# A two-layer hybrid decoder step on 8 cores: weights staged as fp32, casts spread, norm sums on GpSimd

## Chip, cores, metric

One Trainium2 chip, 8 cores, each running the same program on its own data. The metric is the device time in microseconds of the slowest core.

## Reference

One inference step of a trunk with two layers. The even layer mixes by pooling and RWKV-7, the odd one by gated MLP and RG-LRU; each is followed by a squared-ReLU MLP, and a norm ends the trunk.

```python
# layer 0
h = rmsnorm(x, ev_norm_g);  p = h @ ev_w_in               # 1024 -> 2816
x = x + concat(pool_mixer(p[..., :256]), rwkv7_mixer(p[..., 256:])) @ ev_w_out
hf = rmsnorm(x, ff_norm_g[0])
x = x + square(relu(hf @ ff_w1[0])) @ ff_w2[0]             # 1024 -> 4096 -> 1024
# layer 1
h = rmsnorm(x, od_norm_g);  q = h @ od_w_in               # 1024 -> 2048
x = x + concat(gmlp_mixer(q[..., :1024]), rglru_mixer(q[..., 1024:])) @ od_w_out
hf = rmsnorm(x, ff_norm_g[1])
x = x + square(relu(hf @ ff_w1[1])) @ ff_w2[1]
y = rmsnorm(x, final_norm_g)
# rmsnorm(x, g) = x * rsqrt(mean(x*x, -1) + eps) * g, in fp32
```

The recurrent states are carried and given back too.

## The kernel before

A core takes one prompt of 2048 tokens and 64 sample tokens. In the even layer the prompt goes through in 16 chunks of 128 tokens, and the sample is a seventeenth. The steps of a chunk have names: `norm` (`n1` to `n3`, whose last step writes `hb` on VectorE, L434), `prep` (the projection `ev` on TensorE, L450, then gates, keys and pooling), `main` (`turn`, the transposes of L790; `bc`; the inverse `p0` and `lv`; `x`, `ho`, `u`, `h`, and `q1`, VectorE's two reductions L1255 and `cen` L1262 that read the PSUM banks O0 and O1) and a tail (`q2` to `q5`, and the output projection `eo`). `even_steps` (L1386) writes the order of all engines: the main steps of a chunk, with the prep of the next chunk and the tail of the last one spread between them. Each engine walks the same list of steps.

Weights reach TensorE as bf16 tiles of 512 KB from a scratch copy `wbf` in HBM, through six SBUF buffers `WB`, by SyncE's queue in the order of their use (`sp_weights`, L326). The copy is made on the chip: GpSimd issues DMAs from fp32 to bf16, DRAM to DRAM (`pool_cast`, L310). 15 of them stand at the start of its program, 11 for `ev_w_in` and 4 for `ev_w_out`; then each step `slot`, at the start of a chunk's main part, issues seven more, until 91 are issued. A tile's load waits for its cast and for the last reader of its buffer. The constants are loaded by the same queue of SyncE in front of the first chunk's weights.

The eight PSUM banks rotate in the order in which TensorE takes them (`Banks`); the matmuls wait for the reader of the bank that is next.

The MLPs work on three blocks of tokens (`FBS`), each as two halves of 384 (in the last block 288) tokens. `f1` (L1983) makes 32 column tiles of 128, which ScalarE (L2018) and VectorE (L2031) turn into `ac`; `f2` (L2005) sums them into eight tiles, and VectorE adds each to `xall`. The norm ahead of a block: ScalarE squares eight tiles (`act_norm`, L1578) into two buffers, TensorE sums each with a matmul against ones (`pe_norm`, L1598), ScalarE forms the reciprocal root, and VectorE writes `hf` (L1605). This stands between `f1` and `f2` of the block before; in the second MLP the final norm of the block before stands there too.

The odd mixer runs in rounds (`odd_rounds`): block B is finished, N is projected, L is normed. In a round TensorE sums the squares `osq` (L1633) of L with eight matmuls (`pe_on2`, L1642) ahead of the four projections of N (`xr`, `gv`, `gu`, `gt`; L1687 and L1698); GpSimd then multiplies by the gain (L1657) and VectorE by the root (L1665).

## Time and profile before

| | |
|---|---|
| median of 3 runs | 3099.31 us |
| the three runs | 3099.31, 3320.53, 3090.18 us |
| the profiled execution | 3084.27 us |
| its span, slowest core | 3082.7 us (cores 2989.6 to 3082.7) |
| granted TensorE clock, core 0 | 0.901 |
| busy share | TensorE 84%, VectorE 44%, ScalarE 35%, GpSimd 22% |

The profile is of the slowest core, core 0. Busy times overlap between engines. The clock is the share of TensorE's full speed that was granted: 1.0 is 2.4 GHz and 0.5 is 1.2 GHz, and a mean between them tells how long each was held. In the trace the mixer of the first chunk begins at 138.3 us; each chunk's main part begins with its first transposes L790; the first MLP runs from 1621 to 2115, the odd mixer to 2508, the second MLP from 2531 to 3059, the final norm of the last block to the end.

### The profile page before, as it was taken

How to read it: one execution, taken by the hardware profiler on the slowest of the kernel's cores; microseconds unless marked ns; L12 is line 12 of the kernel's file. 1: busy time of each engine (PE TensorE's matmuls, PEld its weight loads, DVE VectorE, ACT ScalarE, POOL GpSimd, SP SyncE). 2: the span in 40 equal slices, each digit the busy share in tenths (PEclk: the TensorE clock that was granted, in tenths of full speed). 3: DMA queues.
4: the chain of work that ended last, by engine and by line, in shares of the span. 5: the costliest groups of instructions: out<-in, count | busy, mean ns of one | idle time of the engine just before them, and what ended most of it. 6: DMA issues, size and time to landing. Idle time of an engine off the chain costs nothing.

```text
span 3082.7 us, 59375 instructions; the slowest of 8 cores (2989.6 to 3082.7 us)
## 1 busy us (share of the span) xinstructions
PE 2587.5 (84%) x21608; PEld 2081.8 (68%) x21608; DVE 1358.5 (44%) x2372; ACT 1087.5 (35%) x2449; POOL 680.7 (22%) x659
## 2 busy tenths in 40 slices
PE   0568779888899899898969999997777779998998
PEld 0467678777888888888845565676666645564666
DVE  0445545455556666666133223133555653133141
ACT  0345434454545555555123112021343333123031
POOL 1432333233434333334020000001343410000000
...
GB/s 113 181 109 158 164 110 94 127 165 165 165 123 183 167 133 117 118 114 70 113 160 127 78 101 83 110 132 146 136 133 122 166 138 103 76 103 103 103 130 106
DMA packets 117416, 388.81 MB, mean 126 GB/s; under 512 B 13920, under 2 KB 38816, under 8 KB 115424
## 3 DMA queue, kind: packets, MB, share of 16 engines
...
## 4 chain that ended last, share of the span: by engine, by line
PE 60%; DMA 9%; DVE 8%; issue 7%; ACT 6%; POOL 5%; SPq 3%; DVEq 0%; ACTq 0%; POOLq 0%
PE psb L1983 15%; PE psb L2005 15%; DMA WB<-bf_ev_w_in 9%; PE psb L450 4%; PE psb L904 3%; PE psb L1598 3%; PE psb L911 3%; SPq L2222 2%; PE psb L790 2%; PE psb L1337 2%; DVE XC L1830 2%; ACT Q L925 2%; PE psb L1642 1%; PE psb L605 1%; PE psb L1097 1%
## 5 line engine op out<-in xcount | busy, mean ns | idle before, releaser
L1983 PE MATMUL psb<-hf,WB 128*128 128x384 bf16 (+1 forms) x3072 | 464.4, 315 | 14.7 <-DMA WB<-bf_ff_w 8.8
L2005 PE MATMUL psb<-ac,WB 128*128 128x384 bf16 (+1 forms) x3072 | 459.9, 313 | 0.1
L1983 PEld LDWEIGHTS psb<-hf,WB 128*128 128x128 bf16 x3072 | 302.1, 98 | 177.0 <-issue 21.5
L2005 PEld LDWEIGHTS psb<-ac,WB 128*128 128x128 bf16 x3072 | 300.4, 98 | 159.7 <-issue 1.1
L2018 ACT ACTIVATE rl<-psb 128x384 f32<-128x384 f32 (+1 forms) x384 | 157.4, 461 | 650.8 <-PE psb L1983 650.8
L2031 DVE TENSOR_TENSOR ac<-rl 128x384 bf16<-128x384 f32 (+1 forms) x384 | 184.7, 522 | 287.6 <-ACT rl L2018 287.2
L450 PE MATMUL psb<-hb,WB 128*128 128x128 bf16 (+1 forms) x2992 | 203.4, 231 | 99.4 <-DMA WB<-bf_ev_w_in 95.6
L946 DVE TENSOR_TENSOR Q<-Q,psb 128x256 fp32r<-128x256 f32 (+1 forms) x432 | 174.6, 446 | 213.2 <-ACT Q L925 142.8
L450 PEld LDWEIGHTS psb<-hb,WB 128*128 128x128 bf16 x2992 | 185.9, 105 | 110.1 <-issue 109.1
L904 PE MATMUL psb<-Q,P 128*128 128x256 f32 (+1 forms) x1152 | 219.7, 314 | 30.9 <-DVE Q L946 29.5
L2040 DVE TENSOR_TENSOR xall<-xall,psb 128x384 f32<-128x384 f32 (+1 forms) x96 | 45.8, 518 | 388.8 <-PE psb L2005 388.8
L926 ACT ACTIVATE P<-psb 128x512 fp32r<-128x512 f32 x288 | 192.7, 674 | 30.1 <-PE psb L911 30.0
L904 PEld LDWEIGHTS psb<-Q,P 128*128 128x128 f32 x1152 | 173.9, 209 | 39.3 <-issue 36.4
L911 PE MATMUL psb<-P,Q 128*128 128x128 f32 x1152 | 184.2, 286 | 4.6 <-DVE Q L946 4.5
L925 ACT ACTIVATE Q<-psb 128x256 fp32r<-128x256 f32 (+1 forms) x432 | 173.2, 494 | 36.5 <-PE psb L911 34.8
L911 PEld LDWEIGHTS psb<-P,Q 128*128 128x128 f32 x1152 | 168.8, 209 | 7.8 <-issue 7.2
L463 ACT ACTIVATE RAW<-psb 128x512 f32<-128x512 f32 (+2 forms) x85 | 50.7, 596 | 264.0 <-PE psb L450 264.0
L1598 PE MATMUL psb<-sq,c_ones 128*128 128x384 f32 (+1 forms) x288 | 114.1, 525 | 35.0 <-ACT sq L1578 32.0
L2200 POOL MEMSET ECp<- 128x12 f32 x1 | 0.1, 110 | 526.8 <-PE psb L2005 526.8
L1598 PEld LDWEIGHTS psb<-sq,c_ones 128*128 128x128 f32 x288 | 50.8, 208 | 95.9 <-issue 91.4
L1578 ACT ACTIVATE sq<-xall 128x384 f32<-128x384 f32 (+1 forms) x144 | 69.3, 494 | 129.8 <-PE psb L1598 102.7
L862 POOL TENSOR_TENSOR Q<-Q,c_ident 128x512 fp32r<-128x512 f32 x48 | 61.1, 1273 | 201.4 <-DVE Q L846 201.4
(272 smaller groups left out, 4367.3 us busy)
## 6 DMA issues: line engine op xcount, KB each, us to landing
WB<-bf_ff_w SPq DMA_DIRECT2D x192, 512.0 KB, 3.2
WB<-bf_ev_w_in SPq DMA_DIRECT2D x187, 512.0 KB, 6.5
WB<-bf_od_w_in SPq DMA_DIRECT2D x72, 512.0 KB, 4.3
WB<-bf_ev_w_out SPq DMA_DIRECT2D x68, 512.0 KB, 10.5
bf_ff_w<-ff_w POOLq DMA_DIRECT2D x64, 512.0 KB, 17.1
WB<-bf_od_w_out SPq DMA_DIRECT2D x36, 512.0 KB, 5.0
xb<-xin SPq DMA_DIRECT2D x16, 512.0 KB, 3.5
xscr<-xb SPq DMA_DIRECT2D x16, 512.0 KB, 2.9
```

The lines of the kernel that those rows point to most:

```text
L450: x = P.e.matmul(ps[:, (2 * a + mi) * n:(2 * a + mi + 1) * n], w[:, k * 256 + mi * 128:k * 256 + mi * 128 + 128], t(hb, ch, k), start=k == ...
L904: x = P.e.matmul(ps[:, (h - h0) * w:(h - h0 + 1) * w], Pb[g][:, h * 128:h * 128 + 128], Q[g][:, h * 256 + c0:h * 256 + c0 + w], start=True ...
L911: x = P.e.matmul(ps[:, h * 128:(h + 1) * 128], Q[g][:, h * 256:h * 256 + 128], Pb[g][:, h * 128:h * 128 + 128], start=True, stop=True)
L925: A.e.activation(out=q4(g, 0)[:, h0:h1, :], in_=src, func=AF.Copy).then_inc(*inc("lvt", p, i, g, *(() if b == len(hs) - 1 else (0,))))
L926: A.e.activation(out=Pb[g][:, :], in_=banks.of("lP", p, i, g)[:, :], func=AF.Copy).then_inc(*inc("lvp", p, i, g))
L946: V.e.tensor_tensor(out=dst, in0=dst.bitcast(F32), in1=src, op=ALU.add).then_inc(*inc("lvT", p, i, g, *(() if b == len(hs) - 1 else (0,))))
L1578: A.e.activation(out=sq[k % 2][:, 0:n], in_=src(k), func=AF.Square).then_inc(*inc("sq", key, k))
L1598: P.e.matmul(ps[:, 0:n], ones[:, :], sq[k % 2][:, 0:n], start=k == 0, stop=k == 7).then_inc(*inc("ssum", key, k))
L1983: x = P.e.matmul(p[:, 0:n], w[:, k * 256 + c % 2 * 128:k * 256 + c % 2 * 128 + 128], hft(k, t0, n), start=k == 0, stop=k == 7)
L2005: x = P.e.matmul(p[:, 0:n], w[:, k * 128:k * 128 + 128], act_of(c, t0, n), start=c == 0, stop=c == 31)
L2018: A.e.activation(out=rl[h][:, 0:n], in_=banks.of("f1", l, c, t0)[:, 0:n], func=AF.Relu).then_inc(*inc("rl", l, c, t0))
L2031: V.e.tensor_tensor(out=act_of(c, t0, n), in0=rl[h][:, 0:n], in1=rl[h][:, 0:n], op=ALU.mult).then_inc(*inc("ac", l, c, t0))
```

## The change

Weights of the first chunk: SyncE loads the 11 fp32 tiles of `ev_w_in` into four staging buffers (`WSTG`, over buffers that `bc`, `p0` and `lv` use later), ScalarE rounds the even ones and VectorE the odd ones into `WB` (steps `wc`), and SyncE stores them to `wbf`, from where later chunks load. The `bc` of chunk 0 waits for the last rounding.

Casts: four of `ev_w_out` in the prep of chunk 0; then one at `ev 4` and one at `gg 0` of each prep of chunks 1 to 16; the other 44 in the first MLP, 15 for a block, each behind a matmul group of TensorE.

Banks: TensorE takes the two banks of `u` right after `x`, before those of `ho`, so that the first bank of the next `turn` is one that `u` releases. On VectorE `q1` stands ahead of `n3`.

MLP norms: GpSimd squares and sums the eight tiles into `pq`, two halves interleaved (30 instructions), and TensorE has one matmul a half; only the first block of the first MLP keeps the old way. The second MLP's first norm is summed in the odd rounds 3 to 6 of B. `f1` waits for `hf` tile by tile.

Odd norm: GpSimd adds `osq` in three halvings, TensorE has one matmul between the projections `gv` and `gu`, and `act_ln4` stands ahead of `act_on2`.

Order of loads and the end: six more tiles are sent ahead of the sample's store, and six ahead of the odd layer's constants; the final norm is stored in two halves of four tiles, with a buffer of its own (`yl`) for the last half.

GpSimd's order around the start of a chunk before, where the casts of a slot stand (L862 is `p0`'s helper, L482 the token shift, L692 the pooling):

```order
L426 TENSOR_TENSOR sqb<-xb_67,c_pcols 128x1024
L313 DMA bf_ff_w<-ff_w 16x16384 x7
L862 TENSOR_TENSOR Q_88<-Q_88,c_ident 128x4x128
L482 TENSOR_TENSOR TA<-RAW 128x256
L862 TENSOR_TENSOR Q_89<-Q_89,c_ident 128x4x128
L862 TENSOR_TENSOR Q_90<-Q_90,c_ident 128x4x128
L692 TENSOR_TENSOR S_116<-EP 128x2x142
L694 TENSOR_TENSOR S_117<-S_116 128x2x140
L696 TENSOR_TENSOR S_116<-S_117 128x136
```

and now, in the prep of a chunk:

```order
L524 TENSOR_TENSOR TB<-RAW 128x768
L524 TENSOR_TENSOR TA<-RAW 128x768
L631 TENSOR_TENSOR AR_73<-Kb,c_pcols 128x768
L314 DMA bf_ff_w<-ff_w 16x16384
L524 TENSOR_TENSOR TB<-RAW 128x768
L314 DMA bf_ff_w<-ff_w 16x16384
L725 COPY PCc_82<-E1p 128x6
L453 TENSOR_TENSOR sqb<-sqb 128x512
L453 TENSOR_TENSOR sqb<-sqb 128x256
```

The seven casts in a row became one before and one after a token shift.

VectorE's order at the end of a chunk's main part before (L1166 and L1169 update the state, L434 is `n3`, L1255 and L1262 are `q1`, L809 copies the turned tiles):

```order
L668 TENSOR_TENSOR Kb<-Kb,LP 128x768
L1166 TENSOR_TENSOR Hp_101<-Hp_100,psb 128x384
L1169 TENSOR_TENSOR Hp_101<-Hp_101,PCc_81 128x384
L434 TENSOR_TENSOR hb<-sqb,rsb 128x1024
L1255 TENSOR_REDUCE s_98<-psb 128x6 x2
L1262 SCALAR_TENSOR_TENSOR cen<-s_98,psb 128x6x64 x2
L809 COPY VT<-psb 128x256
L809 COPY BT<-psb 128x256
```

and now (L476 is `n3`, L1304 and L1311 are `q1`):

```order
L710 TENSOR_TENSOR Kb<-Kb,LP 128x768
L1215 TENSOR_TENSOR Hp_105<-Hp_104,psb 128x384
L1218 TENSOR_TENSOR Hp_105<-Hp_105,PCc_81 128x384
L1304 TENSOR_REDUCE s_102<-psb 128x6 x2
L1311 SCALAR_TENSOR_TENSOR cen<-s_102,psb 128x6x64 x2
L476 TENSOR_TENSOR hb<-sqb,rsb 128x1024
L851 COPY VT<-psb 128x256
L851 COPY BT<-psb 128x256
```

`hb` went behind `cen`.

TensorE's order between `f1` (L1983) and `f2` (L2005) of the second MLP's middle block before; 16 matmuls of 288 columns are the next block's norm, 16 of 384 the final norm of the first:

```order
L1983 MATMUL psb<-hf_133,WB_62 128x384 x32
L1598 MATMUL psb<-sq_128,c_ones 128x288
L1598 MATMUL psb<-sq_129,c_ones 128x288
...
L1598 MATMUL psb<-sq_129,c_ones 128x288
L1598 MATMUL psb<-sq_128,c_ones 128x384
L1598 MATMUL psb<-sq_129,c_ones 128x384
...
L1598 MATMUL psb<-sq_129,c_ones 128x384
L2005 MATMUL psb<-ac,WB_63 128x384 x32
```

and now (L2086 is `f1`, L2106 `f2`, L1677 the sum):

```order
L2086 MATMUL psb<-hf_140,WB_61 128x384 x32
L2086 MATMUL psb<-hf_140,WB_62 128x384 x32
L1677 MATMUL psb<-pq_134,c_ones 128x288
L1677 MATMUL psb<-pq_135,c_ones 128x288
L1677 MATMUL psb<-pq_134,c_ones 128x384
L1677 MATMUL psb<-pq_135,c_ones 128x384
L2106 MATMUL psb<-ac,WB_63 128x384 x32
L2106 MATMUL psb<-ac,WB_64 128x384 x32
```

32 matmuls became four. GpSimd's order there, with the semaphores that each waits for (`ssum` is TensorE's sum of an earlier norm in the same buffers, here that of the next block):

```order
L1667 TENSOR_TENSOR pt<-xall_180 128x288 [waits pqs]
L1669 TENSOR_TENSOR pq_135<-pq_135,pt 128x288 [waits pq]
L1664 TENSOR_TENSOR pq_134<-xall_178 128x384 [waits xf,ssum]
L1664 TENSOR_TENSOR pq_135<-xall_178 128x384 [waits xf,ssum]
L1667 TENSOR_TENSOR pt<-xall_178 128x384 [waits xf,pqs]
L1669 TENSOR_TENSOR pq_134<-pq_134,pt 128x384 [waits pq]
L1667 TENSOR_TENSOR pt<-xall_178 128x384 [waits xf,pqs]
```

The first squares of the final norm stand behind the sums of the next block and wait for TensorE to have read them.

```diff
-    casts = [("ev_w_in", (10, 0), "cast_e0"), ...
+    casts = [("ev_w_out", range(4), "cast_eo"), ("ff_w1", range(16), "cast_f0"), ...
...
+    NST = 11
+    def sp_stage(Y, u):
...
+        if u >= 4:
+            Y.wait_ge(*at("wc_v" if u % 2 else "wc_a", u - 4))
+        Y.e.dma_start(out=WSTG[u % 4][:, :], in_=dr[nm][i]).then_inc(*dma("wst%d" % (u % 4), u))
+    def sp_stage_out(Y, u):
...
+        Y.wait_ge(*at("wc_v" if u % 2 else "wc_a", u))
+        Y.e.dma_start(out=wbf[nm][i], in_=WB[u % NWS][:, :]).then_inc(*dma("wsv%d" % (u % NWS), u))
...
+    def act_wc(A, u):
+        if u % 2 == 0:
+            wc_ready(A, u)
+            A.e.activation(out=WB[u % NWS][:, :], in_=WSTG[u % 4][:, :], func=AF.Copy).then_inc(*inc("wc_a", u))
...
     def dve_bc(V, ch, g):
         if p:
             V.wait_ge(*at("O", p - 1))
+        else:
+            V.wait_ge(*at("wc_a", NST - 1))
...
+    def pe_u_banks(P, ch):
+        for b in range(2):
+            for f in banks.free():
+                P.wait_ge(*f)
+            banks.use(("U", ch.pos, b), (sig("u_v" if b else "u_a"), (ch.pos,)))
...
-        return [s for s in st + [("x", ch), ("ho", ch), ("u", ch), n[1], ("h", ch), n[2], ("q1", ch)] if s]
+        return [s for s in st + [("x", ch), ("ho", ch), ("u", ch), n[1], ("h", ch), ("q1", ch), n[2]] if s]
...
         elif u == "ev" and a[0] == 4:
             pool_kkq(G, ch)
+            if ch.pos:
+                pool_cast(G, 2 + 2 * ch.pos, 3 + 2 * ch.pos)
         elif u == "gg" and a[0] == 0:
             pool_sh(G, ch, "v")
+            if ch.pos == 0:
+                G.wait_ge(*at("wst2", 10))
+                pool_cast(G, 0, 4)
+            else:
+                pool_cast(G, 3 + 2 * ch.pos, 4 + 2 * ch.pos)
...
-        elif u == "slot":
-            pool_cast(G, 15 + 7 * ch.pos, 15 + 7 * ch.pos + 7)
...
+    def pool_norm(G, nm, hs, k, ready):
+        for h, (t0, n) in enumerate(hs):
+            key, before = norm_row(nm, hs, h)
...
+            if k == 0:
+                if before:
+                    G.wait_ge(*at("ssum", before, 7))
+                G.e.tensor_tensor(out=pq[h][:, 0:n], in0=x, in1=x, op=ALU.mult).then_inc(*inc("pqs", key, 0))
+                continue
...
+            G.e.tensor_tensor(out=pt[:, 0:n], in0=x, in1=x, op=ALU.mult).then_inc(*inc("pq", key, k))
+            G.wait_ge(*at("pq", key, k))
+            G.e.tensor_tensor(out=pq[h][:, 0:n], in0=pq[h][:, 0:n], in1=pt[:, 0:n], op=ALU.add).then_inc(*inc("pqs", key, k))
+    def pe_norm_sum(P, nm, hs):
+        for h, (t0, n) in enumerate(hs):
...
+            P.wait_ge(*at("pqs", (nm, t0), 7))
+            P.e.matmul(ps[:, 0:n], ones[:, :], pq[h][:, 0:n], start=True, stop=True).then_inc(*inc("ssum", (nm, t0), 7))
...
-        for k in range(8):
-            x = P.e.matmul(ps[:, 0:n], ones[:, :], osq[:, k * n:(k + 1) * n], start=k == 0, stop=k == 7)
-        x.then_inc(*inc("onss", b))
+        P.e.matmul(ps[:, 0:n], ones[:, :], osq[:, 0:n], start=True, stop=True).then_inc(*inc("onss", b))
+    def pool_on1(G, B):
+        b, n = B.b, B.n
+        for i, k in enumerate((4, 2, 1)):
+            G.wait_ge(*(at("onad", b, i - 1) if i else at("onsq", b)))
+            G.e.tensor_tensor(out=osq[:, 0:k * n], in0=osq[:, 0:k * n], in1=osq[:, k * n:2 * k * n], op=ALU.add).then_inc(*inc("onad", b, i))
...
+    def pool_ffn(G, l):
+        for i, hs in enumerate(FBS):
+            if i + 1 < len(FBS):
+                for k in range(8):
+                    pool_norm(G, "f%d" % l, FBS[i + 1], k, f1_ready if l else f0_ready)
+            if l and i:
+                for k in range(8):
+                    pool_norm(G, "y", FBS[i - 1], k, y_ready)
+            if l == 0:
+                for j in range(15):
+                    G.wait_ge(*(at("f1", 0, 4 * j, hs[1][0]) if j < 8 else at("f2", 0, j - 8, 1, hs[1][0])))
+                    pool_cast(G, POOL_CASTS + 15 * i + j, POOL_CASTS + 15 * i + j + 1)
...
-            if L:
-                pe_on2(P, L)
-            if N:
-                for nm in ("xr", "gv", "gu", "gt"):
+            for nm in ("xr", "gv", "gu", "gt"):
+                if N:
                     pe_oi(P, N, nm)
+                if L and nm == "gv":
+                    pe_on2(P, L)
...
-        pool_cast(G, 0, 15)
...
+            if B and 3 <= B.b < 7:
+                for k in (2 * B.b - 6, 2 * B.b - 5):
+                    pool_norm(G, "f1", FBS[0], k, f1_ready)
+        pool_ffn(G, 1)
...
+        for u in range(4):
+            sp_stage(Y, u)
         sp_x(Y, order[1])
+        for u in range(NST):
+            sp_stage_out(Y, u)
+            if u + 4 < NST:
+                sp_stage(Y, u + 4)
...
+        sp_weights(Y, sent + 4 + NWS)
         sp_eo(Y, sample)
...
+        sp_weights(Y, last_in - 12 * 9 + NWS)
         for nm in LATE_COLS:
```

## Rows read from the trace of the kernel before

**Rows 1.** The page's part 4: shares of the chain by engine, whole span.

```profile
PE 60%; DMA 9%; DVE 8%; issue 7%; ACT 6%; POOL 5%; SPq 3%; DVEq 0%; ACTq 0%; POOLq 0%
```

**Rows 2.** Waits of TensorE, whole span: total us, times, longest us.

```profile
PE psb L450 <- DMA WB<-bf_ev_w_in: 95.6, 23, 17.1
...
PE psb L790 <- DVE cen L1262: 33.8, 15, 2.5
```

**Rows 3.** Busy us: PE, PEld, DVE, ACT, POOL; PEclk, DMA, GB/s; first MLP.

```profile
1621.00:2115.00 494.00, 485.12 (x3136) 312.42 (x3136) 130.50 (x272) 97.60 (x233) 0.27 (x3) 0.99 0.29 101
```

**Rows 4.** The same view, four chunks of the even stage.

```profile
138.30:232.60 94.30, 68.14 (x661) 62.93 (x660) 44.49 (x78) 39.10 (x91) 34.63 (x40) 0.81 0.56 107
...
522.00:621.20 99.20, 86.47 (x731) 80.70 (x731) 48.32 (x83) 41.96 (x98) 31.57 (x33) 0.74 0.51 128
...
887.20:963.10 75.90, 69.35 (x731) 64.63 (x731) 49.35 (x83) 41.73 (x98) 31.82 (x33) 0.93 0.60 166
...
1338.70:1411.30 72.60, 66.99 (x730) 63.06 (x730) 47.22 (x83) 41.17 (x98) 29.65 (x30) 0.96 0.34 121
```

**Rows 5.** DMA, 0:100 us: GB/s in slices; packets, MB, share of engines.

```profile
GB/s 0 221 226 82 135 95 121 136 81 189 27 173 40 189 27 176 40 176 53 173 108 108 149 68 109 120 136 81 149 68 52 197 332 289 317 275 368 347 320 166
...
q0 software_dynamic: 480, 7.87, 70.4%
```

**Rows 6.** Timeline 0:150 us: start, us, instruction [idle before <- releaser].

```profile
85.86 1.28 ACT L2120 ACT_TABLE_LOAD   x1 [85.86 <-DMA c_rk_bd<-rk_bd]
...
94.68 1.23 DVE L434 TENSOR_TENSOR hb<-sqb,rsb 128x1024 bf16<-128x1024 f32 x1 [6.66 <-POOL sqb L426]
...
115.86 1.07 PE L450 MATMUL psb<-hb,WB 128*128 128x128 bf16 x16
```

**Rows 7.** DMA issues, 409:515, then 1112:1188: count, KB, median us to landing.

```profile
WB<-bf_ev_w_out SPq DMA_DIRECT2D x4, 512.0 KB, 26.8
...
WB<-bf_ev_w_out SPq DMA_DIRECT2D x4, 512.0 KB, 4.1
```

**Rows 8.** Timeline, entry of the first MLP.

```profile
1621.36 4.96 PE L1983 MATMUL psb<-hf,WB 128*128 128x384 bf16 x15 [8.82 <-DMA WB<-bf_ff_w]
```

**Rows 9.** TensorE in the MLPs' gaps and the end; PEclk, DMA, GB/s.

```profile
2978.20:2996.60 18.40, 14.83 (x41) 0.91 0.31 108
3059.20:3082.70 23.50, 11.24 (x34) 0.76 0.28 100
2800.40:2832.30 31.90, 23.20 (x64) 0.95 0.14 51
2616.40:2633.80 17.40, 13.72 (x32) 0.90 0.09 30
1707.60:1724.00 16.40, 12.48 (x33) 1.00 0.09 32
1890.60:1905.70 15.10, 10.95 (x33) 0.89 0.09 35
```

**Rows 10.** GpSimd's groups, shapes apart: busy us, mean ns | idle before.

```profile
L1752 POOL TENSOR_TENSOR Mx<-Vn 128x512 f32<-128x512 f32 x16 | 16.3, 1038 | 2.9 <-DVE Vn L1739 1.9
...
L692 POOL TENSOR_TENSOR S<-EP 128x284 f32<-128x284 f32 x16 | 10.6, 660 | 0.0
```

**Rows 11.** Timeline of one odd round.

```profile
2287.78 1.91 ACT L1633 ACTIVATE osq<-xall 128x2048 f32<-128x2048 f32 x1 [17.50 <-DVE ohb L1665]
...
2289.83 5.24 PE L1642 MATMUL psb<-osq,c_ones 128*128 128x256 f32 x16 [7.25 <-ACT osq L1633]
...
2301.90 7.15 PE L1698 MATMUL psb<-ohb,WB 128*128 128x256 bf16 x64
```

**Rows 12.** Timeline, entry of the second MLP.

```profile
2508.61 6.48 PE L1598 MATMUL psb<-sq,c_ones 128*128 128x384 f32 x16
```

**Rows 13.** Groups by line: busy us, mean ns | idle before.

```profile
L2031 DVE TENSOR_TENSOR ac<-rl 128x384 bf16<-128x384 f32 (+1 forms) x384 | 184.7, 522 | 287.6 <-ACT rl L2018 287.2 <-issue 0.4
...
L668 DVE TENSOR_TENSOR Kb<-Kb,LP 128x768 f32<-128x768 f32 (+1 forms) x17 | 37.4, 2198 | 0.0
```

More of the change, by code:

```diff
@@ L233, in _build @@
     inv = top[0]
+    WSTG = [sb("WSTG%d" % i, 2048, at=inv - 18432 + 8192 * i) for i in range(4)]
     Q = [sb("Q%d" % i, 1024, F32R) for i in range(3)]
@@ L266, in _build @@
     sq = [sb("sq%d" % i, 384) for i in range(2)]
+    pq, pt = [sb("pq%d" % i, 384) for i in range(2)], sb("pt", 384)
     rs = sb("rs", 384)
@@ L333, in sp_weights @@
                 Y.wait_ge(*at(plan[u - NWS][2], *plan[u - NWS][3]))
-            Y.wait_ge(*at(cast_of[nm, i], "all"))
+            if u - NWS < NST:
+                Y.wait_ge(*at("wsv%d" % (u % NWS), u - NWS))
+            if nm == "ev_w_in":
+                first = [plan[v][1] for v in range(NST)].index(i)
+                Y.wait_ge(*at("wsv%d" % (first % NWS), first))
+            else:
+                Y.wait_ge(*at(cast_of[nm, i], "all"))
             Y.e.dma_start(out=WB[u % NWS][:, :], in_=wbf[nm][i]).then_inc(*dma("WB%d" % (u % NWS), u))
@@ L837, in dve_bc @@
             V.wait_ge(*at("O", p - 1))
+        else:
+            V.wait_ge(*at("wc_a", NST - 1))
         for e in range(2):
@@ L1091, in pe_u @@
         for b, h0, h1 in ((0, 0, 8), (1, 8, 12)):
-            for f in banks.free():
-                P.wait_ge(*f)
-            ps = banks.use(("U", p, b), (sig("u_v" if b else "u_a"), (p,)))
+            ps = banks.of("U", p, b)
             for h in range(h0, h1):
@@ L1386, in even_steps @@
     def even_steps():
-        st = steps_norm(order[0]) + steps_prep(order[0]) + steps_norm(order[1])
+        st = steps_norm(order[0]) + [("wc", u) for u in range(NWS)]
+        for x in steps_prep(order[0]):
+            st.append(x)
+            if x[0] == "ev" and x[2] < 3:
+                st += [("wc", u) for u in range(NWS + 2 * x[2], min(NWS + 2 * x[2] + 2, NST))]
+        st += steps_norm(order[1])
         for s, ch in enumerate(order):
@@ L2058, in act_final, with ybuf @@
         for t0, n in hs:
-            act_norm(A, ("y", t0), lambda k: xt(k, t0, n), n, lambda k: mlp_done(1, k, t0, n))
+            act_norm_rs(A, ("y", t0), n)
+    def ybuf(t0):
+        return yl if t0 == FHS[-1][0] else yn
     def dve_final(V, hs):
@@ L2063, in dve_final @@
             i = FHS.index((t0, n))
-            dve_norm(V, ("y", t0), lambda k: xt(k, t0, n), lambda k: yn[:, k * 384:k * 384 + n], "fin_g", n, [("yst", (FHS[i - 1][0],))] if i else [("gv_out", ())])
+            if i == 0:
+                free = [("gv_out", ())]
+            elif t0 == FHS[-1][0]:
+                free = [("f1", (1, 31, FHS[-1][0])), ("f1", (1, 31, FHS[-2][0]))]
+            else:
+                free = [("yst", (FHS[i - 1][0], 1))]
+            dve_norm(V, ("y", t0), lambda k: xt(k, t0, n), lambda k: ybuf(t0)[:, k * 384:k * 384 + n], "fin_g", n, free)
     def sp_final(Y, hs):
         for t0, n in hs:
-            Y.wait_ge(*at("nrm", ("y", t0), 7))
-            Y.e.dma_start(out=dr["y"][:, :, t0:t0 + n].rearrange("k p c -> p k c"), in_=v3(yn, 8, 384)[:, :, 0:n]).then_inc(*dma("yst", t0))
+            for j in range(2):
+                Y.wait_ge(*at("nrm", ("y", t0), 4 * j + 3))
+                Y.e.dma_start(out=dr["y"][4 * j:4 * j + 4, :, t0:t0 + n].rearrange("k p c -> p k c"), in_=v3(ybuf(t0), 4, 384, 1536 * j)[:, :, 0:n]).then_inc(*dma("yst", t0, j))
     oblocks = [Blk(b, 256, 1, b == NBLK - 1) for b in range(NBLK)] + [Blk(NBLK, NS, SB, True)]
@@ L2109, in pe @@
         pe_oo(P, oblocks[NBLK])
[L2110 to L2111 removed]
+        pe_norm_sum(P, "f1", FBS[0])
         pe_ffn(P, 1)
[L2113 to L2114 removed]
+        pe_norm_sum(P, "y", FBS[2])
     def act(e):
@@ L2125, in act @@
         mixer_over(A)
-        act_ffn_norm(A, 0, FBS[0])
+        for t0, n in FBS[0]:
+            act_norm(A, ("f0", t0), lambda k: xt(k, t0, n), n, lambda k: f0_ready(k, t0, n))
         act_ffn(A, 0)
@@ L2216, in pool @@
                 pool_ln2(G, N)
+            if B and 3 <= B.b < 7:
+                for k in (2 * B.b - 6, 2 * B.b - 5):
+                    pool_norm(G, "f1", FBS[0], k, f1_ready)
+        pool_ffn(G, 1)
+        for k in range(8):
+            pool_norm(G, "y", FBS[2], k, y_ready)
     def sp(e):
```

81 lines of the change are left out of this document (56 added, 25 removed).

## The prediction

> **What bounds the kernel now.** I read the chain of waits first. It gives TensorE 60% of the span, and the wait of the even stage's first projection for its weight tiles is its largest entry that is not matmul work [rows 1]. The list of what TensorE waited for says how often: 95.6 us in 23 waits of the matmuls of L450 for the tiles `bf_ev_w_in`, and 33.8 us in 15 waits of the transposes L790 for VectorE's `cen` [rows 2]. Third come the busy times by stretch. Inside the first MLP TensorE is busy 485 of 494 us, so nothing is to be had there except at its edges and between token blocks [rows 3]. Fourth, the even stage chunk by chunk: the chunk that begins at 138.3 us takes 94.3, the one at 522.0 takes 99.2, and those from 887.2 us on take about 75 at a granted clock of 0.93 to 0.96 against 0.74 [rows 4]. The reader is to see that the early chunks do the same work as the late ones and lose some 20 us each, and that this has two parts: a wait for weights, and the lower granted clock in which TensorE works for a long stretch afterwards (busy 86.5 us instead of 67 to 69 for the same 730 matmuls).
>
> **Start: -51 us.** 15 casts fill 70.4% of the 16 DMA engines' first 100 us [rows 5]; the constants, queued beside them, land at 85.86, the first `hb` is written at 94.68 and the last projection matmul of chunk 0 runs at 115.86 [rows 6]. Now GpSimd issues none of these. The constants (some 2 MB by the sizes in the code, ahead of the staged tiles) should land near 14 us and `hb` 10 us later (94.68 + 1.23 - 85.86), at 24. SyncE's four staging loads, then one load per rounded tile, need 11 MB, and 5.5 MB of stores run between them. The late slices of those 100 us move 275 to 368 GB/s, so I take 0.32 MB a microsecond: 12.5 MB are left at 23 us, the last tile is in at 62, rounded at 64.5 and used at 66. That is 51 before 116.9 (-35 if the stores go first in the queues, -60 if loads run at 368). The rounding itself, 11 casts of 128x2048 on ScalarE and VectorE, is hidden by the loads, since the engines have nothing else yet.
>
> **Chunks 0 to 7: -149 us.** Before, GpSimd issues 7 casts at the start of each chunk; now one at each of two places. A chunk of the even stage had its four `bf_ev_w_out` tiles in 26.8 us (median from issue to landing) in a window with casts and in 4.1 us in one without [rows 7]. Fifteen casts are 480 packets and 70.4 us of all 16 engines, so each is 32 packets, two for each engine, of 4.7 us together; seven stand in each engine's way with up to 33 us, a single one with 4.7. Against 4.7 us stand six buffers of weights ahead. So I give these eight chunks the 74.9 us of the seven after 887.2 (524.1 us to 1411.3) instead of their 748.9: -149. The first of those seven still has seven casts and takes 75.9 us, so the number does not demand that casts cost nothing. Ends: -165 if the early ones run at the 72.6 us of the fastest, -100 if the waits go and a third of the slow clock stays.
> The DMA packets bear on a rule: the Trainium skill (DMA: Bandwidth & Descriptors, "Queues, rings and completion order") says that each engine alternates between the queues that have work, switching at packet boundaries. The landing times here agree, 26.8 against 4.1 us; by it seven casts delay a load by up to seven pairs of turns and one cast by one, which supports the sum and changes no term.
>
> **Bank order and earlier group statistics: -30 us.** `q1` (the two reductions and `cen`) moves ahead of `hb` on VectorE, and a turn's first PSUM bank is one that `u` releases, not one that `cen` releases. The 15 waits of L790 for `cen`, 33.8 us, should go [rows 2]; late next is `O0`, needed only by the `B` turn, some 2.5 us later, so I keep 4 us. `hb` now comes four instructions later on VectorE; the projection that reads it follows the next chunk's first transposes, and the two reductions with their `cen` take about 2.4 us, so it may be late by that much at most. Ends 0 (the chain behind is as late) and -40.
>
> **First MLP's entry: -4.** Its first tiles are sent before the sample chunk's store; TensorE waited 8.82 us for one [rows 8], but the norm path is as late within some 4 us. Ends 0 and -10.
>
> **Gaps between token blocks: -28 in the first MLP, -27.5 in the second.** Between `f1` and `f2` TensorE did 16 or 32 fp32 matmuls at the pace of ScalarE's squares: 16.4 and 15.1 us in the first MLP, 17.4, 31.9 and 18.4 in the second [rows 9]. Afterwards each pair of halves has two matmuls, for which I take 1.7 us (16, each recorded as two passes, were busy 12.48 us, so two take 1.6). GpSimd's sums need 30 operations. Its 128x284 takes 0.66 us and its 128x512 1.04 [rows 10], so 128x384 takes 0.83 and a pair of halves 25 us, hidden by `f1`'s 86 us: 16.4 + 15.1 - 3.4 = 28 and 17.4 + 18.4 - 3.4 = 32.4 gained. The middle gap is another matter. GpSimd's first square for the final norm waits until TensorE has summed the buffers of the norm before, and TensorE does that after the last `f1` matmul and then waits for the final norm's eight squares: 25 us back to back, 30 with the waits between them, 2 us for the four matmuls. That is 33 against 31.9, and TensorE, idle now where it had 23.2 us of matmuls, loses 4 us of clock behind it: +5. Sum -27.5. Ends: -45 where GpSimd is as quick as back to back, -10 where VectorE delays it.
>
> **Odd mixer: +15.** In a round TensorE waits 7.25 us for `osq`, then sums 5.24 us [rows 11], then GpSimd's gain and the rest follow. Now GpSimd makes three adds (two, one and half a 128x512: 3.7 us) and TensorE one matmul, but behind the first 64 projection matmuls, 7.15 us [rows 11]. Before: `osq` at 2289.7, sum at 2295.1. After: adds done at 2293.7, projection done at 2295.0 (2287.8 + 7.15), sum at 2295.7. So +0.6 a round for eight rounds, and in four rounds GpSimd also has eight operations of the second MLP's norm (6.6 us), of which I put 2.3 on the chain. 5 + 9 = 14, and 1 for the late constants, now behind six tiles. Ends 0 and +35.
>
> **Second MLP's entry: -12.** The norm of its first block is summed inside the odd mixer, so ScalarE's squares and the two trains of eight matmuls (6.48 us [rows 12]) go from the entry. Ends 0 and -18.
>
> **End: -6.5.** Of 23.5 us behind the last `f2` [rows 9] the squares run eight at a time now beside `f2`'s last groups, and the last store is half as large. Ends 0 and -10.
>
> **VectorE beside GpSimd: +5.** GpSimd now works beside VectorE in the MLPs, where it did nothing. What that can cost shows in the even stage: VectorE's L668, which starts beside GpSimd's L426, takes 2.20 us for 128x768, while L2031 takes 0.52 for half as many elements with GpSimd idle, 1.04 for as many [rows 13]. L2031 comes twice in `f1`'s 2.7 us a column tile (86.2 / 32), so it has 1.66 us of slack in each. Ends 0 and +40; I take +5, nearest to the slack.
> The Trainium skill (SBUF — State Buffer, "SBUF: two separate sides") speaks against the change here: one port pair is locked for a whole instruction by either of the two engines. L668's excess of 1.16 us agrees with it. By strict turns a column tile takes 2 x (0.52 + 0.83) = 2.7 us, no longer than now, so by that the term would be near 0; where VectorE loses twice running it is R2.
>
> **Sum.** -51 - 149 - 30 - 4 - 28 - 27.5 + 15 - 12 - 6.5 + 5 = -288. From the profiled execution's 3084.3 that is 2796. The median of the runs is 15 us higher; I put half of it on the sum: **2803 us**.
>
> **Rivals.**
> R1, the casts' toll is moved, not removed: eight chunks with 56 casts lost 149 us, 2.66 for each; 32 casts in the even stage and 44 in the first MLP at that price are +202, so 3005. For it: casts cost bandwidth wherever they are. Against: the chunk at 887.2 took 75.9 us with seven casts [rows 4].
> R2, GpSimd starves VectorE: two GpSimd operations for each of VectorE's, so a column tile takes 2 x (0.52 + 2 x 0.83) = 4.4 us instead of 2.7; 30 operations are 7.5 tiles, +12.5 us for each of five pairs: +62, so 2865. For it: L668 takes more than twice its time [rows 13]. Against: a lost turn there is one, not two.
> R3, better: all fifteen chunks go as the one at 1338.7 did, 72.6 us with its `cen` wait, and lose that too: 15 x 2.3 = 34 more, and the middle gap of the second MLP at 23 us another 10: 2759. For it: nothing but DMA differs between that chunk and an early one. Against: the one at 887.2 took 75.9 at a lower clock [rows 4].
> R4, slower: one short weight wait stays in every chunk, because casts now come twice in each of 16 chunks, and the clock falls behind each, as in the chunk at 522.0 (99.2 us, 0.74). Then 15 x 99.2 = 1488 against 1273, +215, the -30 goes, and the other terms are -109: 3190. It decides from 92 us a chunk. Against: one cast is 4.7 us of queue.
>
> **Chances.** Forecast 0.72 (its own range 2770 to 2845), R1 0.08, R2 0.12, R3 0.05, R4 0.03. A measurement of this kernel tells about 2% from no change; 3037 is that bound below the median of 3099, and only R4 lies above, or R1 with the smaller terms lost: faster 0.95, same 0.03, slower 0.02. The range 2725 to 2895 takes in R2 and R3 and the open ends of the start, the early chunks and the odd mixer; R1 and R4 stay out, some 0.11.
>
> **What would show it.** Right: the last L450 of chunk 0 near 66 us; chunks from the first at 70 to 78 us with a granted clock over 0.9; L450's waits for tiles under 20 us; no L790 wait for `cen`; gaps of 2 us between `f1` and `f2`, and one of some 33 us in the middle of the second MLP in which TensorE waits for GpSimd. Wrong: a chunk of over 85 us, VectorE's L2031 line (its successor) with long idle behind GpSimd, or odd rounds over 47 us.

## The result and the profile after

The changed kernel takes 2974.86 us in the median of four runs (2919.71 to 3153.83; a fifth, not in the median, took 2916.81) beside 3094.74 for the kernel before, and the ratio is 0.946, with a 95% interval of 0.940 to 0.953. It is faster by 165 us between the two profiled executions (3084.27 and 2919.71), where 288 were forecast, and it lies outside the range of 2725 to 2895. (The ratios here leave out runs in which one die held a lower clock; the medians contain them.)

Page of the kernel after, slowest core (core 5): span, busy time, and TensorE's granted clock in 40 slices.

```profile
span 2918.2 us, 59026 instructions; the slowest of 8 cores (2867.4 to 2918.2 us)
...
PE 2516.8 (86%) x21258; PEld 2046.8 (70%) x21258; DVE 1405.0 (48%) x2377; ACT 1038.4 (36%) x2327; POOL 939.7 (32%) x915
...
PEclk7887997999797889976689999998888879997999
```

TensorE's share rose from 84% to 86%, but its clock still has slices at 7, and at 6 in the last chunks. The list of TensorE's waits of the same core (total us, times, longest) answers to [rows 2]:

```profile
PE psb L1901 <- POOL Vn L1888: 70.3, 8, 10.4
...
PE psb L1677 <- POOL pq L1669: 33.3, 4, 29.9
...
PE psb L948 <- DVE Q L990: 29.7, 18, 2.0
...
PE psb L2086 <- DVE hf L1704: 19.0, 16, 10.1
...
PE psb L492 <- ACT WB L353: 11.7, 3, 5.5
...
PE psb L492 <- DVE WB L358: 8.5, 3, 3.9
...
PE psb L832 <- DVE cen L1311: 7.8, 10, 0.9
```

No wait for `bf_ev_w_in` is among them, and `cen` costs 7.8 us instead of 33.8: of the two waits that the change was to remove, one is gone and the other is down to a quarter. The chunks of the even stage (PE, PEld, DVE, ACT, POOL busy, then clock, DMA share and GB/s), against [rows 4]:

```profile
93.27:174.45 81.18, 78.26 (x661) 73.24 (x661) 41.91 (x74) 38.41 (x89) 28.93 (x28) 0.76 0.43 101
...
261.54:335.31 73.77, 69.41 (x732) 64.39 (x731) 48.21 (x81) 41.63 (x98) 29.39 (x28) 0.93 0.53 137
...
409.89:497.28 87.39, 82.13 (x733) 76.66 (x731) 48.23 (x84) 41.75 (x98) 30.10 (x28) 0.79 0.36 116
497.28:566.34 69.06, 64.66 (x733) 60.47 (x731) 48.07 (x81) 41.42 (x98) 29.38 (x28) 1.00 0.46 146
```

With no wait for weights in either, one chunk takes 69 us and the one before it 87, for the same 733 matmuls. The clock makes the difference: 1.00 against 0.79. Between the chunks' first transposes the 15 chunks take 1185.6 us (79.0 each; 1273.0 before), seven of them with a stretch of 34 to 38 us at 1.2 GHz. Those seven take 86.2 us in the mean, the other eight 72.8. Below is such a stretch in the chunk at 409.9 and the same place in the next (start and end, length, PE busy, clock, DMA share, GB/s):

```profile
452.00:456.00 4.00, 2.09 (x19) 1.00 0.26 87
456.00:460.00 4.00, 4.00 (x24) 0.56 1.21 369
...
464.00:488.00 24.00, 24.00 (x153) 0.50 0.01 1
...
492.00:496.00 4.00, 4.00 (x46) 0.74 0.01 2
540.00:544.00 4.00, 2.09 (x18) 1.00 1.06 247
544.00:548.00 4.00, 4.00 (x33) 1.00 0.02 4
548.00:564.00 16.00, 16.00 (x198) 1.00 0.00 1
```

The timeline of TensorE at that place:

```profile
453.26 0.48 PE L948 MATMUL psb<-Q,P 128*128 128x256 f32 x2
455.65 0.47 PE L948 MATMUL psb<-Q,P 128*128 128x256 f32 x2 [1.91 <-DVE Q L990]
...
466.55 5.38 PE L1097 MATMUL psb<-VT,G 128*128 128x64 f32 x24
...
476.10 5.38 PE L1186 MATMUL psb<-VT,G 128*128 128x64 f32 x24
...
553.52 2.89 PE L1186 MATMUL psb<-VT,G 128*128 128x64 f32 x24
```

The reader is to see that TensorE is busy 2.09 us of four in both chunks (it waits 1.91 us for VectorE's `Q`, in the last levels of the inverse), that the clock falls at 456 in one and not in the other, and that it stays at half until some 494 although TensorE is busy all that time: mostly with the fp32 matmuls of 64 columns of `x`, `ho` and `u`, which take 5.38 us for 24 at 1.2 GHz and 2.89 at 2.4. It rises only as the chunk ends.

The clock's records in the traces of all eight cores show what separates a short stretch from a long one. TensorE has this wait, of over 1.7 us, in 108 chunks, and beside 87 of them the clock falls. How long it stays down goes with the moment of the fall, counted from the end of the wait: from 0.2 us before to 0.55 us behind it, 10 us (30 times); 0.6 to 1.33 us behind it, 34 to 38 us (36 times); 1.35 to 2.2 us behind it, 7 us (21 times). A short stretch is over about as `x` begins; a long one lasts through `x`, `ho` and `u`. The kernel before had this wait and these three bands too.

The gaps in the MLPs and the end, against [rows 9]:

```profile
1579.20:1580.50 1.30, 1.30 (x6) 1.00 0.01 3
1746.90:1747.90 1.00, 1.00 (x6) 1.00 0.00 0
2488.20:2489.60 1.40, 1.40 (x7) 1.00 0.22 29
2655.90:2690.50 34.60, 4.18 (x10) 0.58 0.05 15
2837.30:2838.60 1.30, 1.30 (x7) 1.00 0.15 32
2901.20:2918.20 17.00, 2.86 (x7) 0.58 0.38 139
```

What TensorE waits for in the longest, by the timeline:

```profile
2687.02 1.62 PE L1677 MATMUL psb<-pq,c_ones 128*128 128x384 f32 x2 [29.93 <-POOL pq L1669]
```

All gaps between `f1` and `f2` are down to 1.0 to 1.4 us but the middle one of the second MLP, where TensorE waits 29.93 us for GpSimd.

### The profile page after: what moved, and what is told of

The parts are those of the page before. It is cut to its first block, busy times and chain, and to the rows that moved or that the text cites. A ratio compares the mean times of both kernels' runs of the same rounds, so it can differ in the third digit from the quotient of the medians.

```text
span 2918.2 us, 59026 instructions; the slowest of 8 cores (2867.4 to 2918.2 us)
## 1 busy us (share of the span) xinstructions
PE 2516.8 (86%) x21258; PEld 2046.8 (70%) x21258; DVE 1405.0 (48%) x2377; ACT 1038.4 (36%) x2327; POOL 939.7 (32%) x915
## 4 chain that ended last, share of the span: by engine, by line
PE 74%; DVE 7%; POOL 5%; issue 5%; ACT 5%; DMA 2%; SPq 0%; DVEq 0%; POOLq 0%; ACTq 0%
PE psb L2106 16%; PE psb L2086 16%; PE psb L492 5%; PE psb L948 4%; PE psb L955 3%; PE psb L871 3%; PE psb L1386 2%; PE psb L1097 2%; PE psb L1146 2%; PE psb L1186 2%; ACT Q L969 2%; PE psb L1206 2%; DVE XC L1933 2%; PE psb L2046 1%; PE psb L647 1%
## 5 line engine op out<-in xcount | busy, mean ns | idle before, releaser
L2086 PE MATMUL psb<-hf,WB 128*128 128x384 bf16 (+1 forms) x3072 | 469.8, 316 | 19.0 <-DVE hf L1704 19.0
L2106 PE MATMUL psb<-ac,WB 128*128 128x384 bf16 (+1 forms) x3072 | 460.1, 313 | 0.0
L2086 PEld LDWEIGHTS psb<-hf,WB 128*128 128x128 bf16 x3072 | 301.0, 98 | 187.7 <-issue 33.2
L2106 PEld LDWEIGHTS psb<-ac,WB 128*128 128x128 bf16 x3072 | 301.0, 98 | 159.7 <-issue 2.3
L2132 DVE TENSOR_TENSOR ac<-rl 128x384 bf16<-128x384 f32 (+1 forms) x384 | 199.8, 561 | 264.4 <-ACT rl L2119 264.1
L948 PE MATMUL psb<-Q,P 128*128 128x256 f32 (+1 forms) x1152 | 218.4, 312 | 31.1 <-DVE Q L990 29.7
L492 PE MATMUL psb<-hb,WB 128*128 128x128 bf16 (+1 forms) x2992 | 187.7, 222 | 26.4 <-ACT WB L353 11.7
L948 PEld LDWEIGHTS psb<-Q,P 128*128 128x128 f32 x1152 | 172.5, 207 | 39.6 <-issue 36.8
L492 PEld LDWEIGHTS psb<-hb,WB 128*128 128x128 bf16 x2992 | 171.0, 100 | 36.7 <-issue 36.7
L1801 PE MATMUL psb<-ohb,WB 128*128 128x256 bf16 (+1 forms) x864 | 107.0, 291 | 65.8 <-DVE xall L2054 34.1
L1801 PEld LDWEIGHTS psb<-ohb,WB 128*128 128x128 bf16 x864 | 85.8, 107 | 88.2 <-issue 69.8
L314 POOL DMA_DIRECT2D bf_ff_w<-ff_w x64 | 32.8, 512 | 275.4 <-PE psb L2106 157.9
L1664 POOL TENSOR_TENSOR pq<-xall 128x384 f32<-128x384 f32 (+1 forms) x16 | 13.6, 868 | 333.5 <-PE psb L1677 217.7
L1667 POOL TENSOR_TENSOR pt<-xall 128x384 f32<-128x384 f32 (+1 forms) x112 | 91.9, 821 | 88.6 <-DVE xall L2141 74.7
```

What stands on the lines that cost most here:

```text
L492: x = P.e.matmul(ps[:, (2 * a + mi) * n:(2 * a + mi + 1) * n], w[:, k * 256 + mi * 128:k * 256 + mi * 128 + 128], t(hb, ch, k), start=k == ...
L948: x = P.e.matmul(ps[:, (h - h0) * w:(h - h0 + 1) * w], Pb[g][:, h * 128:h * 128 + 128], Q[g][:, h * 256 + c0:h * 256 + c0 + w], start=True ...
L1667: G.e.tensor_tensor(out=pt[:, 0:n], in0=x, in1=x, op=ALU.mult).then_inc(*inc("pq", key, k))
L1801: x = P.e.matmul(ps[:, mi * n:(mi + 1) * n], w[:, k * 256 + mi * 128:k * 256 + mi * 128 + 128], ohb[:, k * n:(k + 1) * n], start=k == 0, s ...
L2086: x = P.e.matmul(p[:, 0:n], w[:, k * 256 + c % 2 * 128:k * 256 + c % 2 * 128 + 128], hft(k, t0, n), start=k == 0, stop=k == 7)
L2106: x = P.e.matmul(p[:, 0:n], w[:, k * 128:k * 128 + 128], act_of(c, t0, n), start=c == 0, stop=c == 31)
```

## The experiments

"Mean chunk" is the time from the first transposes of a chunk to those of the next, over 15 chunks and the 8 cores' traces. It is 82.3 us before and 76.9 after. Each ratio is against the kernel before, on the same chip. The runs e1 to e4, e5 to e8, e9 to e11 and e12 are from four chips; across these groups the ratios and the chunks compare better than the times in us.

| run | ratio (95%) | mean chunk, us |
|---|---|---|
| after | 0.946 (0.940 to 0.953) | 76.9 |
| e1_bank_old | 0.930 (0.920 to 0.939) | 75.7 |
| e2_slot_casts | 0.978 (0.970 to 0.986) | 84.2 |
| e3_on2_y | 0.927 (0.918 to 0.937) | 77.5 |
| e4_fill | 0.937 (0.931 to 0.943) | 77.9 |
| e5_b3_bank_old | 0.920 (0.912 to 0.928) | 76.1 |
| e6_b3_q1_first | 0.922 (0.916 to 0.929) | 75.7 |
| e7_b3_eo_late | 0.914 (0.907 to 0.922) | 75.0 |
| e8_b3_lv_fill | 0.901 (0.894 to 0.909) | 73.2 |
| e9_fill_bank_old | 0.917 (0.911 to 0.924) | 76.0 |
| e10_fill_one | 0.917 (0.904 to 0.929) | 75.1 |
| e11_fill_norm_mid | 0.902 (0.893 to 0.911) | 73.3 |
| e12_fill_slot_casts | none | 82.8 (cores 4 to 7) |

**e1_bank_old: the old bank order.**

```diff
-            pe_u_banks(P, ch)
...
-        return [... ("h", ch), ("q1", ch), n[2]] if s]
+        return [... ("h", ch), n[2], ("q1", ch)] if s]
```

> The changed kernel without its bank order (banks of u taken late again) and with n3 ahead of q1 on VectorE. Theory A (the missing gain of the even stage is TensorE's granted clock: 7 of 15 chunks of the slowest core hold 32 to 38 us at 1.2 GHz, which no wait explains): the L790-like wait for cen returns, 2.4 us a chunk, but the sum of the 15 chunks (1185.6 us in the changed kernel) moves by how many long half-clock stretches remain, between -60 and +60 us. Theory B (bank order is worth what was predicted, 2 us a chunk): every chunk is 2 to 3 us longer, +30 to +40 us in all, and the number of half-clock stretches stays.

The waits for `cen` came back (33.3 us in 15 waits), and the kernel became faster: 2880 to 2888 us beside 2917 to 2933. On its core 0, behind the first chunk, those of some 74 and 76 us alternate, with one of 88.5, where the changed kernel has chunks of 69 to 87. Theory B is out: the part that the forecast had at -30 us made the changed kernel slower. The clock does not fall less often here: it also falls at the turn now, 110 times on the eight cores, for 3 to 7 us. But of the 65 falls behind the wait for `Q` 54 come over 1.5 us behind it, in the band of 7 us, and six in the band of 34 to 38 us. That this kernel's falls land there is, as far as the runs show, luck.

**e2_slot_casts: seven casts in a row again.**

```diff
     ... (the casts in the preps and in the first MLP taken out)
+        elif u == "slot":
+            pool_cast(G, 4 + 7 * ch.pos, 11 + 7 * ch.pos)
```

> The changed kernel with its casts back at the start of each chunk's main part, seven in a row (chunks 0 to 10), and none in the first MLP. If the removed waits for weights came from seven casts in a row, the first projection waits for tiles again for 60 to 100 us in chunks 0 to 10, and the even stage is 60 to 130 us longer. Rival (the casts' toll is moved, or the waits came from the 15 starting casts alone): no waits come back, the even stage stays within 20 us and the first MLP is up to 20 us shorter.

TensorE waits for weights again (total, times, longest):

```profile
PE psb L492 <- DMA WB<-bf_ev_w_in: 121.1, 19, 19.1
```

Chunks take 84.2 us instead of 76.9, and the kernel about 110 more (3029 to 3045 us beside 2917 to 2933). Casts in a row make the waits; R1 is out.

**e3_on2_y: two edits in later stages.**

```diff
-                if L and nm == "gv":
+                if L and nm == "xr":
...
+    def pqb(nm):
+        return sq if nm == "y" else pq
```

> Two edits in separate stages. The norm sum of the odd rounds stands behind the projection xr instead of gv: if TensorE's projections ahead of it (at 1.2 GHz after their wait) hold it up, a round goes from 47.8 to 44.5 us, -26 us in eight rounds; rival: GpSimd's three adds end the wait, then nothing changes. The final norm sums in buffers of its own (sq): if GpSimd's wait for TensorE's reading of the shared ones makes the gap in the middle block of the second MLP, it goes from 34.6 to about 3 us, -31; rival: GpSimd cannot do 60 operations beside f1, the gap stays over 15 us. Together -57 us by the first readings.

The middle gap is gone. What stands there now is all busy, at full clock:

```profile
2643.30:2645.60 2.30, 2.30 (x10) 1.00 0.39 100
```

The odd rounds went only half the way: those without norm operations of the second MLP take 44.5 us (2007.1, 2051.6, 2096.4, 2141.0 are the starts of the norm's matmul) instead of 47.7, those with them 47 to 50. The odd mixer as a whole gained 11 us, not 26. In the changed kernel the projections ahead of the norm matmul start after a wait of 5.95 us (timeline of TensorE in one round, and its clock in two stretches of it):

```profile
2096.58 6.15 PE L1801 MATMUL psb<-ohb,WB 128*128 128x256 bf16 x32 [5.95 <-DVE xall L2054]
...
2106.07 0.60 PE L1740 MATMUL psb<-osq,c_ones 128*128 128x256 f32 x2
```

```profile
2096.00:2100.00 4.00, 3.42 (x17) 0.50 0.00 0
...
2104.00:2108.00 4.00, 4.00 (x37) 1.00 0.80 259
```

The 64 projection matmuls took from 2096.6 to 2106.1, 9.5 us, where the forecast had 7.15. And GpSimd, late with the eight operations, holds up the next adds.

**e4_fill: denser matmuls in x, ho and u.**

```diff
+    def pe_fill(P, ps):
+        for i in range(5):
+            P.e.matmul(ps[:, :], C["ident"][:, 0:64].bitcast(BF16), C["m2_p"][:, :].bitcast(BF16), start=True, stop=True)
```

> The changed kernel with five more bf16 matmuls of 128x512 on constants, whose results are overwritten, at the start of each of x, ho and u in all 16 chunks (about 1.1 us for five at full clock, 3.2 us a chunk). Theory A (the clock falls because of what TensorE does in x, ho and u, and denser matmuls there hold it): the long half-clock stretches go or become short, the 15 chunks take 70 to 74 us each, 1050 to 1110 us instead of 1185.6, so -75 to -135. Rival (the fall does not depend on what runs there): the stretches stay and the kernel is 40 to 60 us longer.

Behind the first, chunks take 72.7 to 84.3 us, and half-clock stretches are 7 to 24 us, none longer; the mean, 77.9, holds some 3.2 us of added work, and the kernel, at 2907 to 2910 us, gains little. So what runs there shortens the stretch, but does not prevent it.

**e5_b3_bank_old and e6_b3_q1_first: e3 with the old bank order, with and without the earlier q1.**

```diff
-            pe_u_banks(P, ch)
```

> Both edits of the run e3_on2_y and the old bank order with n3 ahead of q1, as in the run e1_bank_old. If the edits lie in separate stages and add up: 2880 less about 55 us, so 2815 to 2835, chunks of 74 to 76 us. Rival (the shorter odd and MLP stages do not add to a shorter even stage): over 2860.

> The edits of e3_on2_y with the old bank order alone (q1 stays ahead of n3). Theory: the wait of the first transposes for cen (2.4 us before) shrinks to 1 to 1.5 us since q1 comes sooner; if it is the missing wait at the turn that shifts the chunks so that long half-clock stretches come in half of them, a small wait leaves some of them: mean chunk 74 to 78 us. If q1 ahead of n3 is what matters, it looks like the changed kernel: 76 to 79 us.

e5 took 2846 to 2864 us, beside 2873 to 2878 for e3 and 2880 to 2888 for e1, so the edits add only in part. In e5 the waits for `cen` are 33.9 us, with no to two chunks over 83 us behind the first on a core; in e6, with 15.8 us of them, chunks of 70 to 75 us stand beside two to seven of 86 to 87 on each core, and the kernel takes as long (2849 to 2865). So half the wait gives more long stretches (31 on the eight cores for 11) and shorter chunks between them, and the sum is the same.

**e7_b3_eo_late: real dense work ahead of x.**

```diff
-                sides.append((steps_tail(order[s - 1]), 0.0, 0.4))
+                sides.append((steps_tail(order[s - 1]), 0.0, 0.4 if ch.sample else 0.85))
```

> The edits of e3_on2_y, with the bank order of the changed kernel, and the output projection of the chunk before (64 dense bf16 matmuls, 3.7 us) moved from the first third of a chunk to just ahead of x. Theory A (the clock falls near the end of the inverse, where TensorE waits and its matmuls are small, and stays down through x, ho and u because nothing dense runs there): long stretches become rarer, mean chunk 70 to 74 us, total 2790 to 2850. Rival (the fall comes as before, a few us earlier or later): mean 76 to 79 us, total 2870 to 2890.

The kernel took 2831 to 2834 us, 40 less than e3. No chunk behind the first is over 80 us on any core, but few are near 70 either: most take 74 to 77. The clock falls behind the wait for `Q` in 111 of 120 chunks, but stays down for over 14 us only twice, where e3 has 43 such stretches: Theory A holds for what lets it rise again. TensorE waits longer for `Q` in the inverse now (43.8 us in 18 waits of L948 for 29.7 after), which accounts for one part of that; the rest was not followed up.

**e8_b3_lv_fill: denser matmuls at the end of the inverse.**

```diff
+        if i in (5, 6):
+            for f in banks.free():
+                P.wait_ge(*f)
+            for j in range(2):
+                P.e.matmul(psb[banks.i % 8][:, :], C["ident"][:, 0:64].bitcast(BF16), C["m2_p"][:, :].bitcast(BF16), start=True, stop=True)
```

> The edits of e3_on2_y and two more bf16 matmuls of 128x512 on constants (0.43 us at full clock, results overwritten) ahead of each of the last six level steps of the inverse, 2.6 us a chunk, part of it in waits of TensorE. Theory A: the fall of the clock near the end of the inverse goes or comes later, mean chunk 71 to 74 us. Rival (the fall is set by x, ho and u alone): long stretches stay in 4 to 7 of 15 chunks and the mean is 78 to 81 us.

Every chunk but the first takes 72.5 to 74.6 us, on all cores (one takes 76.1), with the 12 added matmuls in it, and the kernel 2785 us in its fastest runs. The rival is out, and the size of Theory A is right. But the added matmuls do not fill TensorE's wait for `Q`; they stand behind it. The waits are as they were, and the clock still falls there (core 5: waits, the timeline of TensorE, and the clock in three stretches, the last one in `x`, `ho` and `u`):

```profile
PE psb L953 <- DVE Q L995: 29.8, 19, 2.0
```

```profile
353.84 0.47 PE L953 MATMUL psb<-Q,P 128*128 128x256 f32 x2 [1.90 <-DVE Q L995]
...
354.65 0.61 PE L937 MATMUL psb<-c_m_p,c_ident 128*128 128x512 bf16 x2
```

```profile
352.00:356.00 4.00, 2.16 (x16) 0.95 1.13 211
356.00:360.00 4.00, 4.00 (x21) 0.62 0.43 65
364.00:376.00 12.00, 12.00 (x143) 1.00 0.01 2
```

Of 112 chunks with this wait 62 have a fall, where the changed kernel has 87 of 108, and in all 62 the clock is back within 7 us, before `x`. So the added matmuls shorten the stretch; they do not prevent the fall. A rival would be that they only shift the moment of the fall. Against it: e8, e9 and e11 have 27 falls at 0.6 to 1.33 us behind the wait, the band that gave 34 to 38 us 36 times out of 36 in the changed kernel, and none of the 27 lasts 7 us.

**e9_fill_bank_old: what the bank order is worth without long stretches.**

```diff
     ... (the added matmuls as in e8)
-            pe_u_banks(P, ch)
...
-        return [... ("h", ch), ("q1", ch), n[2]] if s]
+        return [... ("h", ch), n[2], ("q1", ch)] if s]
```

> The filled inverse of e8_b3_lv_fill (12 more bf16 matmuls a chunk) with the old bank order and n3 ahead of q1. With the clock held, the bank order and the earlier q1 should be worth what was predicted for them, about 2 us a chunk: chunks of 75 to 76 us instead of 73.2, the kernel 25 to 45 us slower than e8 (2810 to 2830). Rival (the bank order is worth nothing by itself, its wait only moves): within 10 us of e8.

Chunks take 76.0 us against 73.2, and the kernel 2832 to 2836 us against 2785; the waits for `cen` are back:

```profile
PE psb L832 <- DVE cen L1318: 34.6, 15, 2.4
```

Fifteen times 2.7 us are 41 us, where the forecast had 30. The waits themselves are 25 of them (34.6 less the 9.9 of e8). With them the clock falls at the turn too, 109 times on the eight cores for under 4 us each, which e8 does not have; that is enough for the rest. The forecast's 30 counted the waits alone.

**e10_fill_one: half the filling.**

```diff
-            for j in range(2):
+            for j in range(1):
```

> As e8_b3_lv_fill with one extra matmul instead of two ahead of each of the last six level steps. If half the filling still holds the clock, chunks take 71 to 72.5 us, the kernel 2755 to 2775. If it does not, long half-clock stretches come back in some chunks: mean 74 to 77 us, 2800 to 2850.

Most chunks without a fall take 70.7 to 71.6 us, but up to four in 15 on a core take 90 again. Half is not enough.

**e11_fill_norm_mid: GpSimd's norm operations in its own idle time.**

```diff
+                if 4 <= B.b < 8:
+                    pool_norm(G, "f1", FBS[0], 2 * B.b - 8, f1_ready)
                 pool_ln6(G, B)
...
+                if 4 <= B.b < 8:
+                    pool_norm(G, "f1", FBS[0], 2 * B.b - 7, f1_ready)
                 pool_gm(G, B)
```

> As e8_b3_lv_fill, with GpSimd's eight norm operations of an odd round moved from its end into two idle stretches of GpSimd in the middle (one k ahead of Vn, one ahead of oym; rounds 4 to 7 instead of 3 to 6). If they hold up the next round's adds, as the rounds of 48 to 50 us beside the 44.5 of the others suggest, four rounds lose 3 to 5 us each: -10 to -18 us against e8. Rival (they delay Vn instead): no change.

Its first sum for the second MLP stands at 2275.5 us instead of 2282.1: 6.6 us, less than expected. Three of four runs take 2774 to 2783 us, but the ratio, 0.902, does not tell it from e8 with 0.901; cores lie close together:

```profile
core 1: 2766.3 us, clock 0.937
core 2: 2776.5 us, clock 0.934
```

**e12_fill_slot_casts: seven casts in a row in the kernel of e11.**

```diff
     ... (all of e11; the casts in the preps and in the first MLP taken out)
+        elif u == "slot":
+            pool_cast(G, 4 + 7 * ch.pos, 11 + 7 * ch.pos)
```

> The kernel e11_fill_norm_mid with the casts of e2_slot_casts: seven in a row at the start of each of chunks 0 to 10, none in the first MLP. It prices the removed waits with the inverse filled. If the waits cost their own length and the clock behind them, as the forecast of 149 us for eight chunks had it, chunks 0 to 10 are 10 to 15 us longer again: +110 to +150 us (2885 to 2925). If only the waits themselves cost, +60 to +90. If the clock alone was the cost, under +30.

It has no ratio, and of its one profile only cores 4 to 7 are read: TensorE waits 72, 102, 106 and 157 us there for tiles, and the 15 chunks take 82.8 us each against 73.3, +142 us, of which 122 in the first eight. The waits themselves are about three quarters of it. Its fastest run, 2934 us, is 156 over the mean of e11's fastest three.

## Why the prediction was wrong, step by step

The terms, measured between the same marks in the two profiled executions (core 0 before, core 5 after):

| step | forecast | measured |
|---|---|---|
| start, to the first transposes | -51 | -45.0 |
| chunks 0 to 14 (casts -149, bank order -30) | -179 | -87.4 |
| from chunk 15 to the end of the first f1 | -4 | +4.0 |
| gaps of the first MLP | -28 | -29.2 |
| odd mixer | +15 | +34.2 |
| entry of the second MLP, to the end of its first f1 | -12 | -4.5 |
| gaps of the second MLP | -27.5 | -30.4 |
| end | -6.5 | -6.5 |
| VectorE beside GpSimd | +5 | 0 |
| sum | -288 | -164.8 |

**The step that failed is the base of the even stage.** "So I give these eight chunks the 74.9 us of the seven after 887.2 ... instead of their 748.9", and then 2 us less for the bank order. The 74.9 was a time of one core at a clock of 0.93 to 0.96 and was taken for the time of a chunk without waits. It is a time with a clock that happened to hold: those seven chunks have no half-clock stretch over 7 us, but in the same execution cores 1, 3, 5 and 7 have one chunk of 91.6 to 91.9 us, the fourteenth, where no cast runs any more. The miss in this step is 91.6 of the 123 us. For the chunks without a long stretch the forecast is right: 1273 - 179 us over 15 chunks are 72.9 each, and the eight such chunks of core 5 take 72.8. The seven others take 86.2, which makes up the miss.

What no term contained is that the clock falls behind TensorE's wait for `Q`, which is no wait for weights and which the change left as it was. Long stretches became more frequent with the change: 38 in 120 chunks on the eight cores at this place, where the kernel before has 22, four of them in the 32 chunks behind its casts. Where the falls land is not set by the change in any way that the runs explain; e1, with the wait of 2.4 us back, has few long ones and is faster than the change.

The other parts of that step stand in the main. In a kernel with the added matmuls, casts in a row cost 142 us over eleven chunks (e12, four cores of one profile; 122 in the first eight, forecast 149), and the bank order with the earlier `q1` saves 41 (e9, forecast 30).

R4 named the mechanism (the clock falls, a chunk at 99.2) and gave it the wrong trigger: it tied the fall to waits for weights, in all chunks, and priced it by a chunk that had both. The right question was whether the fall happens with no wait for weights. Two of the prediction's own signs of being wrong came: chunks of over 85 us, and odd rounds over 47 us.

**Odd mixer, +34 for +15.** "Projection done at 2295.0 (2287.8 + 7.15)" took the duration from a stretch at full clock. After TensorE's wait of 5.95 us the same 64 matmuls take 9.5. The 0.6 us a round were 3.3 (47.7 us for 44.4 before). e3 with 44.5 us shows it for the rounds without norm operations; for those with them the sum stays in part unexplained.

**Start, -45 for -51.** The constants landed at 16.15 us for 14, the last projection matmul of chunk 0 ended at 73 for 66. TensorE waits 20 us for the roundings in six waits, and the roundings wait 58 us in nine for their loads, as forecast; the last tile is rounded at 65.9 for 64.5. The rest is TensorE's order: ahead of that tile's matmuls stands L571, which waits 4.97 us for ScalarE's `TH`. A size was off, not the mechanism.

**Entries of the MLPs.** The earlier loads removed the 8.8 us wait for the tile, but the norm ahead is as late, and in both MLPs the first f1 now waits for `hf` tile by tile (19.0 us in 16 waits); the first f1 takes 94.2 us for 86.2 and 100.1 for 85.6, which gives most of it back.

**Right:** the gaps and the end, to 3 us a row; the middle gap, forecast at 33 and measured at 34.6, with its cause (e3 removes it; the 4 us of clock put behind it were 0.8, as the `f2` after it takes 84.2 us for 83.4); the casts (R1 is out); and VectorE beside GpSimd: the second block's f1 takes 83.2 us for 83.4 before, as L2031 (now L2132) went from 0.52 to 0.56 us a piece and TensorE covers it, so R2 is out.

**Open:** why the clock falls behind some of these waits and not behind others, since chunks alike in busy time differ in it; what sets the moment of a fall; and the rest of e7's 75 us.
